# A recurrent decoder with expert gathers: its nine token tiles cut into chunks of 2, 3 and 3 1/2 instead of 3, 3 and 2 1/2

**Profiler page.** One profiled execution on the slowest core, in us unless ns is written; L12 is line 12 of the kernel. 1 busy time (PEld: TensorE's weight loads), 2 busy tenths in 40 slices (PEclk: granted clock), 3 DMA queues, 4 the chain that ended last, 5 costly groups with the idle time before them and its releaser, 6 DMA issues.

```text
span 3796.4 us, 36930 instructions
## 1 busy us (share of the span) xinstructions
PE 2851.5 (75%) x9988; PEld 1237.4 (33%) x9988; DVE 2506.3 (66%) x6218; ACT 1362.7 (36%) x3775; POOL 1435.6 (38%) x1493
## 2 busy tenths in 40 slices
PE   7899868677799888756687688778656677755565
PEld 5575433333344334312334344234212222211121
DVE  7611277686666578867688665579867566766774
ACT  2410113354444342233344544242224444333343
POOL 0500014475334343344365243343344324454441
PEclk8989989897899989878898899989878888877788
DMA  5433249999899999999999999999999889999995
GB/s 168 132 119 122 91 156 420 375 328 347 349 419 419 416 420 405 386 421 411 371 363 372 357 419 419 412 410 412 385 420 420 311 318 389 418 421 421 410 394 230
DMA packets 246572, 1326.57 MB, mean 349 GB/s; under 512 B 53136, under 2 KB 65936, under 8 KB 106320
## 3 DMA queue, kind: packets, MB, share of 16 engines
q0 software_dynamic: 156672, 1140.92, 74.2%
q1 hardware_dynamic: 89696, 183.30, 13.7%
HBM read 1305.87 MB, written 18.25 MB: 349 GB/s over the span
## 4 chain that ended last, share of the span: by engine, by line
DMA 35%; issue 18%; DVE 16%; PE 15%; ACT 4%; SPq 4%; POOL 2%; DVEq 0%; POOLq 0%; ACTq 0%
DMA ring<-in_uv,idxu 33%; PE psC L669 7%; DVE ring L1402 7%; PE psF L363 4%; SPq L1515 2%; SPq L1527 2%; PE psF L635 1%; PE psF L557 1%; POOL ring L1475 1%; DMA o_y<-xn 1%; ACT dg L909 1%; ACT coef L902 1%; DMA su<-xaT 1%; DVE xn2c L1387 1%; DMA sy<-yg 1%
## 5 line engine op out<-in xcount | busy, mean ns | idle before, releaser
L1475 POOL DMA_INDIRECT ring<-in_uv,idxu x1088 | 1258.8, 1157 | 2154.5 <-PE psC L669 1343.6
L669 PE MATMUL psC<-ring,dg 128*64 128x512 f32 x4352 | 1308.5, 728 | 753.7 <-ACT dg L909 752.0
L1402 DVE CUSTOM_DVE_ANT_0 ring<-ring,xn2c 128x1024 f32<-128x1024 f32 x1088 | 1320.5, 1228 | 756.0 <-DMA ring<-in_uv,idxu 744.4
L669 PEld LDWEIGHTS psC<-ring,dg 128*64 128x64 f32 x4352 | 340.6, 156 | 1571.9 <-issue 1569.9
L898 ACT ACTIVATE act<-dot 128x2 f32<-128x2 f32 x544 | 110.5, 203 | 1650.2 <-DVE dot L1402 1648.7
L363 PE MATMUL psF<-xnT,wr 128*128 128x384 f32 (+1 forms) x1728 | 575.4, 484 | 6.2 <-DVE V L1162 4.5
L363 PEld LDWEIGHTS psF<-xnT,wr 128*128 128x128 f32 x1728 | 326.0, 194 | 286.5 <-issue 109.9
L909 ACT ACTIVATE dg<-fold,coef 128x64 f32<-128x64 f32 x1088 | 321.2, 340 | 32.4 <-PE psC L669 30.4
L902 ACT ACTIVATE coef<-act,gw 128x1 f32<-128x1 f32 x1088 | 261.2, 287 | 17.9
L363 PE MATMUL psF<-xn2T,wr 128*128 128x384 f32 (+1 forms) x768 | 255.9, 480 | 1.2 <-ACT xn2T L819 1.2
L898 ACT ACT_TABLE_LOAD x142 | 182.2, 1283 | 30.3 <-DVE dot L1402 27.9
(11 more groups left out here) (250 smaller groups left out, 2433.7 us busy)
## 6 DMA issues: line engine op xcount, KB each, us to landing
wr<-in_w_wq SPq DMA_DIRECT2D x48, 512.0 KB, 7.9
ring<-in_uv,idxu POOLq DMA_INDIRECT x1088, 12.9
wr<-in_w_xb SPq DMA_DIRECT2D x24, 512.0 KB, 7.9
wr<-in_w_gb SPq DMA_DIRECT2D x24, 512.0 KB, 6.2
wr<-w_m SPq DMA_DIRECT2D x24, 512.0 KB, 6.1
wr<-in_w_ga SPq DMA_DIRECT2D x24, 512.0 KB, 7.8
wr<-in_w_gp SPq DMA_DIRECT2D x24, 512.0 KB, 7.8
wr<-in_w_yb SPq DMA_DIRECT2D x24, 512.0 KB, 7.7
```

The lines of the kernel that those rows point to most:

```text
L669: ins = nc.tensor.matmul(psC[TS * half:TS * (half + 1), ab, :], dg[:, G % DIAGS, :], ring[:, G % RING, D + 512 * half:D + 512 * (half + 1) ...
L1402: ins = v.tensor_tensor_reduce(ring[:, G % RING, 0:D], ring[:, G % RING, 0:D], xn2c[:, side_of(G, o), :], 1.0, 0.0, ALU.mult, ALU.add, dot ...
L1475: pool.indirect_dma_start(out=ring[:, G % RING, :], out_offset=None, in_=a["uv"], in_offset=bass.IndirectOffsetOnAxis(ap=idxu[:, u % 2, k: ...
```

**Timings so far.**

| | before |
|---|---|
| median of 3 runs | 3799.29 us (3798.39 to 3800.45) |
| profiled execution | 3798.17 us, span 3796.4 us |
| busy: TensorE, VectorE, ScalarE, GpSimd | 2851.5, 2506.3, 1362.7, 1435.6 us |
| gathers | 1,088, 1140.92 MB; first issued at 547.40 us, last at 3741.2 us |
| other DMA (weights, tokens, shuffles) | 183.30 MB |
| chain that ended last, largest shares | DMA 35%, issue 18%, VectorE 16%, TensorE 15% |

**Computes.**

```python
xn = rms_norm(x, g_mix); proj = xn @ w_in            # 1024 -> 512 + 4 * 1024 columns
ya = s5_branch(...)                                  # complex recurrence over time, then a GLU
yb = rglru_branch(...)                               # short convolution, gates, linear recurrence
merged = sigmoid(ga) * (ya @ w_a) + sigmoid(gb) * (yb @ w_b)
x = x + merged @ w_out
q = rms_norm(x, g_ffn) @ w_q                         # 8 heads x 2 halves x 128
s = q . sub_keys; top 16 of 128 in each half; top 16 of the 16 x 16 sums
u, v = u_tab[idx], v_tab[idx]                        # 128 experts for each token, rows of 1024
x = x + sum_k softmax(top)_k * gelu(u_k . xn2) * v_k
x = x + (p @ w_ple) * sigmoid(rms_norm(x, g_ple) @ w_gate)
y = rms_norm(x, g_final)                             # and the final recurrent states
```

**Change tried.** The chunks hold 2, 3 and 3 1/2 tiles, so a front is up to 448 columns wide instead of 384. To make room, 5 tiles of x are kept instead of 6 (four are spilled to memory instead of three), 4 weight slots instead of 5, 3 slots of gate weights instead of 4. The choices are stored by tile in 6 places instead of by chunk in 2 times 3. The output projection goes half by half: its first four products fill one bank for each tile, VectorE adds that half to x, then come the second four; with 4 tiles the two halves share 2 of the 6 banks. It is held back until the tile whose place it takes is finished. Some buffers of the front move.

```diff
-KEEP = 6
-WRING = 5
-RIRING = 4
+KEEP = 5
+PLACES = 6
+WRING = 4
+RIRING = 3
-SPANS = [(0, 3), (3, 3), (6, 2)]
+SPANS = [(0, 2), (2, 3), (5, 3)]
-WIDE = P * MOST
+WIDE = max(p.n for p in PARTS)
...
-            yield from till(mark[c, "ya", KD - 1] + 6)
+            yield from till(max(mark[c, "ya", KD - 1] + 6, first_slot(max(k.end - KEEP, 0)) + 3))
             pe.wait_ge(g.mg_ok, KD * (c + 1))
             for j in range(8):
                 half, kk = j // 4, j % 4
...
+                if j == 4:
+                    yield from till(mark[c, "wout", 3] + 4)
                 for i, o, rows in k.tiles:
+                    if kk == 0 and half == 1 and i >= 2:
+                        pe.wait_ge(g.x2a_ok, k.first + i - 1)
                     for f in range(2):
-                        ins = nc.tensor.matmul(psF[0:rows, 3 * half + i, :], mgT[:, 2 * kk + f, P * i:P * i + rows],
+                        ins = nc.tensor.matmul(psF[0:rows, (4 * half + i) % 6, :], mgT[:, 2 * kk + f, P * i:P * i + rows],
...
-            for i, o, rows in k.tiles:
-                yield mark[c, "wout", 7] + 3
-                if i == 0:
-                    ve.wait_ge(g.used, AT[c, "wout", 7] + 1)
...
+            for half, done in ((0, g.x2a_ok), (1, g.x2_ok)):
+                yield mark[c, "wout", 4 * half + 3] + 3
+                ve.wait_ge(g.used, AT[c, "wout", 4 * half + 3] + 1)
+                for i, o, rows in k.tiles:
...
+                    v.tensor_tensor(xs[0:rows, o % KEEP, 512 * half:512 * (half + 1)], xr[0:rows, i, 512 * half:512 * (half + 1)],
+                                    psF[0:rows, (4 * half + i) % 6, :], ALU.add).then_inc(done, 1)
...
-                yield mark[c, "sc", j] + 3
+                yield max(mark[c, "sc", j] + 3, first_slot(max(k.end - PLACES, 0)))
```

More of the change, by code:

```diff
@@ L223, in build @@
     SVS = put.at[0]
-    sv = put("sv", [P, 2, MOST, HEADS, 2, TOPK])
-    si = put("si", [P, 2, MOST, HEADS, 2, TOPK])
+    sv = put("sv", [P, PLACES, HEADS, 2, TOPK])
+    si = put("si", [P, PLACES, HEADS, 2, TOPK])
     xn2c = put("xn2c", [P, 2, D])
@@ L242, in build @@
     xnT = region(XNT, A1)("xnT", [P, KD, WIDE])
-    xr = region(XNT, A1)("xr", [P, MOST, D])
+    xr = region(XNT, A2)("xr", [P, MOST, D])
     xaT = region(A1, A2)("xaT", [P, 4, WIDE])
@@ L248, in build @@
     yaT = region(A2, YBT)("yaT", [P, 4, WIDE])
-    xn2s = region(A1, YBT)("xn2s", [P, MOST, D])
-    xt = region(YBT, MREG)("xt", [P, MOST, D])
+    xn2s = region(YBT - 4 * D * MOST, YBT)("xn2s", [P, MOST, D])
+    xt = region(MREG - 4 * D * MOST, MREG)("xt", [P, MOST, D])
     ybT = region(YBT, MREG)("ybT", [P, KD, WIDE])
@@ L313, in build @@
       sq2_ok xn2T_ok qT_ok act_ok coef_ok diag_ok l2_exp x3_ok ss3_ok sq3_ok gate3_ok ss4_ok sq4_ok a_own
-      ms_ok xn_ok xnT_ok s5_arg s5_ready kd_ok v_ok conv_ok den_ok yb_ok ya_done mg_ok x2_ok ms2_ok xn2_ok top_ok
+      ms_ok xn_ok xnT_ok s5_arg s5_ready kd_ok v_ok conv_ok den_ok yb_ok ya_done mg_ok x2a_ok x2_ok ms2_ok xn2_ok top_ok
       dot_ok l2_top idx_ok gw_ok ms3_ok xn3_ok xn3T_ok x4_ok ms4_ok y_ok v_own
@@ L565, in front @@
                 pe.wait_ge(g.xn2_ok, o + 1)
+                if i >= 3:
+                    pe.wait_ge(g.xn2T_ok, o - 2)
                 for f in range(KD):
-                    ins = nc.tensor.transpose(psF[:, i + 3 * (f // 4), P * (f % 4):P * (f % 4) + rows],
+                    ins = nc.tensor.transpose(psF[:, i % 3 + 3 * (f // 4), P * (f % 4):P * (f % 4) + rows],
                                               xn2s[0:rows, i, P * f:P * (f + 1)], ident[0:rows, 0:rows])
@@ L807, in front @@
             for i, o, rows in k.tiles:
-                sc.wait_ge(g.x2_ok, o + 1)
+                sc.wait_ge(g.x2_ok, k.end if k.sample else o + 1)
                 own(nc.scalar.activation(xn2s[0:rows, i, :], xs[0:rows, o % KEEP, :], ACT.Square,
@@ L819, in front @@
                     ins = nc.scalar.activation(xn2T[:, 4 * b:4 * b + 4, P * i:P * i + rows],
-                                               psF[:, i + 3 * b, :].rearrange("p (k n) -> p k n", k=4)[:, :, 0:rows], ACT.Copy)
+                                               psF[:, i % 3 + 3 * b, :].rearrange("p (k n) -> p k n", k=4)[:, :, 0:rows], ACT.Copy)
                 ins.then_inc(g.xn2T_ok, 1)
@@ L1197, in front @@
                 ve.wait_ge(g.gffn_in, 16)
-            for i, o, rows in k.tiles:
-                yield mark[c, "wout", 7] + 3
-                if i == 0:
-                    ve.wait_ge(g.used, AT[c, "wout", 7] + 1)
[L1202 to L1207, removed]
+            for half, done in ((0, g.x2a_ok), (1, g.x2_ok)):
+                yield mark[c, "wout", 4 * half + 3] + 3
+                ve.wait_ge(g.used, AT[c, "wout", 4 * half + 3] + 1)
+                for i, o, rows in k.tiles:
+                    if o >= KEEP:
+                        ve.wait_ge(g.spill_out, 16 * sum(1 for s in SPILLED if s + KEEP < k.end))
+                    ve.wait_ge(xr_in[i], 16 * loads_of(i, c))
+                    v.tensor_tensor(xs[0:rows, o % KEEP, 512 * half:512 * (half + 1)], xr[0:rows, i, 512 * half:512 * (half + 1)],
+                                    psF[0:rows, (4 * half + i) % 6, :], ALU.add).then_inc(done, 1)
             yield mark[c, "wout", 7] + 6
@@ L1227, in front @@
                 for i, o, rows in k.tiles:
-                    best = sv[0:rows, c % 2, i, h, s, :]
+                    best = sv[0:rows, o % PLACES, h, s, :]
                     tiles.append((psF[0:rows, 3 + j % 3, P * i:P * (i + 1)], srep[0:rows, i, :], best[:, 0:8], best[:, 8:16],
@@ L1248, in front @@
                 for i, o, rows in k.tiles:
-                    ins = v.tensor_copy(si[0:rows, c % 2, i, h, s, :], sih[0:rows, i, :])
+                    ins = v.tensor_copy(si[0:rows, o % PLACES, h, s, :], sih[0:rows, i, :])
                 ins.then_inc(g.top_ok, 1)
@@ L1254, in place @@
             o, h = UNITS[u]
-            p = PART_OF[o]
-            return p.c % 2, [i for i, t, _ in p.tiles if t == o][0], h
+            return o % PLACES, h
         def choose_best(u):
-            half, i, h = place(u)
+            at, h = place(u)
             n = rows_of(UNITS[u][0])
-            own(v.tensor_tensor(cand[0:n], sv[0:n, half, i, h, 0, :].unsqueeze(2).broadcast_to([n, TOPK, TOPK]),
-                                sv[0:n, half, i, h, 1, :].unsqueeze(1).broadcast_to([n, TOPK, TOPK]), ALU.add))
+            own(v.tensor_tensor(cand[0:n], sv[0:n, at, h, 0, :].unsqueeze(2).broadcast_to([n, TOPK, TOPK]),
+                                sv[0:n, at, h, 1, :].unsqueeze(1).broadcast_to([n, TOPK, TOPK]), ALU.add))
             alone(ve)
@@ L1291, in choose_rows @@
         def choose_rows(u):
-            half, i, h = place(u)
+            at, h = place(u)
             s = u % 2
             n = rows_of(UNITS[u][0])
-            own(v.tensor_tensor(hot[0:n], hot[0:n], si[0:n, half, i, h].unsqueeze(2).broadcast_to([n, 2, TOPK, TOPK]),
+            own(v.tensor_tensor(hot[0:n], hot[0:n], si[0:n, at, h].unsqueeze(2).broadcast_to([n, 2, TOPK, TOPK]),
                                 ALU.mult))
```

**Forecast.** The prediction took the opening as exposed and DMA as full behind it, with TensorE binding for about 130 gathers after the change. 165 us added, 120 removed gave 45 slower, shaded to 20: 3818 us, range 3735 to 3890.

**Effect.** The kernel now needs 1.1% more time.

The changed kernel takes 3838.66 us (median of 4 runs, 3838.37 to 3840.7) against 3798.84 us before: ratio 1.0109, 95% interval 1.0093 to 1.0125, so it is 40 us slower. The profiled execution has a span of 3836.9 us.

A forecast was written before the change was run, and what follows sets the result against it.

The forecast's parts named there:

- The opening: Stage before the first gather, a third of its columns removed: about 120 us saved, first gather near 425 us.
- up to the output projection: Opening before that projection: 52 us saved on 480 matmul instructions, about 20 in the first 190 us.
- the projection: Output projection in the opening: 14 us saved by fewer columns.
- queries and choices: Queries, scores and choosing in the opening, 124.4 us for three tiles: some 36 us saved.
- The sum of what the change adds: Binding 75 us, flush 65, third front some 20, one more spill about 5: 165 us added.
- the shading of that sum: Last step: 165 added less 120 removed, 45 us slower, lowered to 20 because some stalls existed before.
- The first chunk: Second front beside 256 gathers instead of 384: some 75 us lost to TensorE and 65 to the flush.
- TensorE's binding beside the gathers: Second front: 3.9 us of TensorE against some 3.3 of DMA per gather, about 130 gathers, some 75 us lost.
- The flush: 32 gathers before the boundary: all 16 query products and choices left, about 100 us, 35 still moving data, 65 lost.
- The third front: 448 columns, output projection held back to the fifth tile: flushes about half its choices, some 20 us.
- one more spill: Spilling one more tile was claimed to cost about 5 us.
- The route on the other side: Denser front mostly hidden behind the gathers, only flushes cost: about 3755 us; chance of faster 0.38.

**Why the prediction was right in sign and too small.**

The main cause of the outcome: the second front, three tiles wide, has only 256 gathers to hide behind instead of 384, and the third is 448 columns wide instead of 320. TensorE and VectorE, busy with the fronts, free the places of the gathers' ring more slowly, and when a front's rest is done at once ahead of a chunk's end (the flush), not at all: there the gathers stood still for 65.9 us in one piece. The two chunks with a front beside them took 166 us more (96 and 70, one moved tile of 325 us allowed for), and the shorter opening gave 121 us. It was shown by taking work away: with half of the products and most of the choosing left out in the later fronts, the new division was 52 us faster than the old one with the same left out (3734.89 against 3787.23 us); with all the work it is 40 us slower. So the work that was left out costs 92 us more in the new division than in the old, of some 160 us that are given back (the opening's 120 and the 40). The pause alone is not the loss: with a faster pace for the fronts, which shortened the longest wait of the gathers from 65.9 to 24.8 us, the kernel took 3828.87 us, 10 us less.

- The opening was forecast to shrink by 120 us, with the first gather at 425 us; it shrank by 119.6, with the first gather at 427.8. The terms held too: up to the output projection 70 us (forecast 72), the projection about 15 (14), queries and choices 33 (36). TensorE was busy for 354 of the 428 us (485 of 547 before), and its columns fell by a third.
- The sum of what the change adds, 165 us, met the 166 measured. Added to the opening it gave 45 us slower, or 3844 us; 40 were measured.
- The step that failed is the shading of that sum from 45 to 20 us, "as some stalls existed before". It took off 25 us where 5 were to be taken off. The terms of the sum were put beside a kernel whose gathers kept DMA full (a share of 1.02 between 1045 and 1140 us, where a front's products run), so they were differences already; and the stall that mattered most didn't exist there. In the kernel before the choices of keys for its second and third fronts were done by 1594 and 2724 us, well ahead of the chunks' ends at 1718 and 2883, DMA stood at a share of 1.00 in these tiles, and the longest wait for a ring place from 1420 to 1720 us was 8.1 us. In the changed kernel the choices ended at 1304 and 2529 us, 64 and 74 us ahead of the chunks' ends at 1368 and 2603.
- That the sum of 165 us came out is luck: its terms were off and made up for each other. The first chunk was put at 140 us and took 96. Of these 140, TensorE's binding beside the gathers was put at 75 us; leaving out half of the products gave 46 us in that chunk, and some 6 in the kernel before. The flush was put at all 16 query products; some eleven were left for it.
- The third front was put at 20 us and took 70. Of that, 40 lie in its first tile (440 us instead of 400) and 30 in the two others together (795 instead of 765). The 30 all but went when products and choices were lightened: the two tiles stood at 761 us there, against 754 in the kernel before with the same left out; halving the products alone gave nothing in them. The output projection of this front is held back to the chunk's last tile; whether that hold adds to the loss was not tried.
- The 40 us stayed in every form. About ten of them come with the smaller buffers and the halved projection, which lengthened such a tile from 400 to 410 us in the old division. A part of the rest lies with GpSimd, which has 48 steps of the recurrence to do between gathers where it had 32, at 3.6 us a gather, where the other gathers of that tile took 3.0 in the kernel before (286 us for 96) and those of a tile with little beside it 2.5: 10 to 18 us for the 16 more, an estimate from these rows. No run took these steps away, so this is argued and not shown, and the last 10 to 20 us are open.
- The smaller buffers and the projection by halves were priced at 5 us, for one more spill, a figure that no run shows by itself. With the old division put back and these kept, the kernel took 3819.91 us, 18 us over the one before (3801.67 us beside it). Which of them costs it was not taken apart.

So of some 160 us given back, 92 go with the packed work of TensorE and VectorE and 18 with the buffers and halves, if these cost the same in the new division; about 50 remain, some 30 of them in the tile of the 40.

The route on the other side, that a denser front stays hidden and only flushes cost, would have needed TensorE to have room beside the gathers. It had 6 of 95 us left at the old pace, and at the new one it was busy for 95.00 of 95.00 us, with DMA down from 419 to 346 GB/s.

**What to carry to other kernels.**

When a stage that runs alone is shortened by moving its work under another, price the hiding place first: here TensorE was busy for 89 of 95 us beside the gathers, and a chunk of two thirds the size left no room for the same front. Work that has not been dealt out when a chunk ends comes out in one piece, and it stops the stream beside it when the engine that does the rest is the one that feeds the buffers back (expert sums freeing ring places); dealing it out faster only helps as far as the engines have room, here by 10 us. Look at every engine for that: here GpSimd, busy for 38% of the whole, was busy or waiting for its own results for 157 of 180 us of one stretch. And once a sum is made of differences, don't take something off it for stalls that both kernels have.

**What the runs showed of the hardware that was not expected.**

Leaving out work on TensorE made the work that was left slower. With half of the products gone from the changed kernel's later fronts its busy time fell from 2873.8 to 2556.0 us, but the mean granted clock fell with it, from 0.854 to 0.83 of full speed; in the first tile with a front beside it from 0.82 to 0.77. The matmuls that were left there became a little longer: 524 ns instead of 508 for the 384-column ones, 779 instead of 755 for the expert sums. These are means over two levels, 1.2 and 2.4 GHz, and the engine had been less busy there, 278 of 450 us instead of 335 of 461. The Trainium skill says in "TensorE: Matmul & The Clock Gate", section "What's actually happening", that the throttled clock is the default and activity releases it. The trace agrees in the main, with a granted clock of 0.77 beside the lower busy share and 1.00 in the flush, where TensorE was busy throughout. One stretch doesn't fit: from 808 to 828 us of the changed kernel TensorE was busy for 20.00 of 20.00 us at 0.50, the lower level, after 80 us in which it had been busy for 43; most of its matmuls there had 48 columns. So the level can't be read off the busy share of the same stretch.

The flush itself was limited by two engines at nearly the same time: with TensorE's products halved the pause stayed at 65.8 us (65.9 before that), with VectorE busy for 64.8 of 75 us around it and TensorE waiting for its choices; only with both lightened did it fall to 39.9 us.
